# Two of eight token tiles through all experts on TensorE, six by gathers, with mixing and routing packed to run earlier

## The chip, the cores and the metric

One core of one Trainium2 chip runs the whole program. The metric is the device time of one execution in microseconds; the value of a kernel is the median of its runs. The five engines that appear are TensorE (PE, with its weight loads as PEld), VectorE (DVE), ScalarE (ACT), GpSimd (POOL) and SyncE (SP, which only issues transfers here). Each engine runs its own instruction list in order and waits on semaphores.

## The reference, cut to what matters

A model layer on 1024 tokens of width 1024, with 128 lead rows in front (112 of them padding): nine tiles of 128 rows, of which eight give an output. All data is fp32.

```python
n = rmsnorm(h, norm_mix_g);  proj = n @ w_in                      # 1024 -> 3080
ym = mlstm_mixer(...)      # 4 heads, a state carried from tile to tile
ys = stick_breaking_mixer(...)  # 8 heads, each tile against all earlier tiles
h = h + concat(ym, ys) @ w_out
n = rmsnorm(h, norm_ffn_g)
# peer_ffn, for each block of 128 tokens:
q = (xt @ w_query).reshape(T, 8, 2, 128)
s = einsum('thpc,pnc->thpn', q, sub_keys)
sv, si = top_k(s, 16)                       # per head and half
fv, fi = top_k(sv0[:, None] + sv1[None, :], 16)
eidx = si0 * 128 + si1 at fi;  g = softmax(fv)          # 8 x 16 of 16384 experts
act = gelu(einsum('td,thkd->thk', xt, expert_u[eidx]))
h = h + einsum('thk,thkd->td', g * act, expert_v[eidx])
out = rmsnorm(h, norm_final_g)
```

The last part decides the time: each token names 128 experts, and each expert is one row of 4 KB in expert_u and one in expert_v. Both tables together hold 134 MB.

## The kernel before, in words

First the nine tiles are projected one after the other (`ORDER`, six units of 512 columns each), while tile 1 is mixed between them (`MIXED_AT`); w_query is folded with the sub keys into `w_score`. The projections of all tiles go to DRAM.

Then comes one long loop over slots, the same loop on each engine, written with 128 slots to a tile (`SLOTS`), eight heads `G` of 16 slots. In a slot:

- POOL gathers by indirect DMA one row of expert_u per token (`gather_u`, 128 rows of 4 KB, 0.52 MB) into a ring of `RING_U` = 7 buffers, and one row of expert_v for the head before (`gather_v`) into a ring of `RING_V` = 10. They alternate in one list. `gather_u(n)` waits until DVE has done dot n-7; `gather_v` waits for the sum that frees its buffer.
- DVE takes the dot product of the rows with the tokens (`dot`, line 1398), which lie in PSUM (`xs`; the first `AHEAD` = 3 dots of a tile read a copy in `xs_ahead`).
- Every fourth slot PE sums four rows' worth of expert_v with weights (`sum_set`), 16 recorded matmuls on four column groups, five sets behind the slot (`V_LAG`).
- Once for 16 slots a head is routed: PE `scores` (8 matmuls of 256 columns) at slot 4 of the head, DVE's seven steps of top-k and index work in slots 8 to 14 (`routing`), PE and ACT turning the indices in slot 15. Heads are routed two heads ahead of their gathers (`ROUTE`).
- Tile T+1 is mixed while tile T is gathered (`mixing`): a head part in slots 0 to 20; then a block per earlier tile of `period(M)` slots, in the order PE `z`, ACT `ln_z` (six activations), DVE `make_sp`, PE `s`, ACT `exp_a`, PE `av`, next `z`; then `w_out`, the norm and its transpose from slot 71 (`TAIL_AT`). The period is 8 slots for tiles up to 5 and 5 slots for tile 8.

Since all engines walk the same slots in order, an engine that waits in a slot holds back everything behind it. At a tile's end DVE adds the residual and normalises, SP stores the tile.

Of the kernel before, what the change touches and what calls it, by code (L numbers as in the profile page):

```python
# [45 lines left out]
RING_U = 7  # L46
SET = 4
RING_V = 10
V_SETS = -(-RING_V // SET)
HEADS = LAST * PH  # L50
# [10 lines left out]
AHEAD_AT = TAIL_AT + 26  # L61
OUT_AT = TAIL_AT + 2
FIRST_SLOT = (ROUTE + 1) * TOPK
FOLDS_AFTER = {118: (8, 20), 127: (20, 32)}
# [17 lines left out]
FILLS = 11  # L82
# [19 lines left out]

def period(M):

    return min(8, (TAIL_AT - BLOCKS_AT) // (M + 1))

# [11 lines left out]
def slots(T):  # L118

    return SLOTS if T <= LAST else 2 * TOPK  # L120


# [10 lines left out]


def counted(n):

    return min(max(n, 0), HEADS)


def states_before(I, o):  # L140

    return 1 + min(I // PH + (I % PH * TOPK + o > 12), LAST)
# [40 lines left out]
def program(nc, xT, xn_in, w_in, w_gates, w_out, w_queryT, sub_t, mlstm_w, gain_cols,  # L183
            gate_bias, expert_u, expert_v, out):
    with ExitStack() as ctx:
# [9 lines left out]
        top_dram = nc.dram_tensor("top_dram", (MH, TILES * P), F32).ap()  # L195

# [86 lines left out]
        square_out = at(0, 1024)  # L283
        hx = at(2048, 1024)

        y = [sb(f"y{i}", [P, D]) for i in range(2)]
        n2T = sb("n2T", [P, KC, P])
        kept = [sb(f"kept{i}", [P, 2 * MIX]) for i in range(1, KEPT)]
# [5 lines left out]
        idx_v = sb("idx_v", [P, PH, TOPK], I32)  # L294
        gate = sb("gate", [P, KEPT_HEADS, TOPK])
        gate_sum = [sb(f"gate_sum{i}", [P, PH]) for i in range(2)]
        gate_inv = [sb(f"gate_inv{i}", [P, PH]) for i in range(2)]
        dots = sb("dots", [P, KEPT_HEADS * TOPK])
# [36 lines left out]
        yss2 = small[:, 36:38]  # L335
        srt = sb("srt", [P, 2, TOPK])
        sri = sb("sri", [P, 2, TOPK], U32)
        rest = sb("rest", [P, 256])
        graw = rest[:, 0:TILES * 2 * MH].rearrange("p (t g) -> p t g", t=TILES)
        cand = sb("cand", [P, TOPK, TOPK])  # L340
# [5 lines left out]
        iota16 = sb("iota16", [P, TOPK])  # L346
        iota_i = sb("iota_i", [P, TOPK], I32)
# [19 lines left out]
        def b2(i):  # L367
            return bank[i][:, 0:2 * (MD + 1)].rearrange("p (h e) -> p h e", h=2)


        consts_in, late_in, gain_rows_ready = sem("consts_in"), sem("late_in"), sem("gain_rows_ready")
        fill = sem("fill")
# [8 lines left out]
        staged_act, staged_dve = sem("staged_act"), sem("staged_dve")  # L381
# [17 lines left out]
        hh_done, dstate_done, inter_ready, state_ready = (  # L399
            sem("hh_done"), sem("dstate_done"), sem("inter_ready"), sem("state_ready"))  # L400
# [8 lines left out]
        osq_ready, oss_ready, ors_ready, on_ready, onT_done, ys_ready = (  # L409
            sem("osq_ready"), sem("oss_ready"), sem("ors_ready"), sem("on_ready"), sem("onT_done"), sem("ys_ready"))  # L410
        x_in, mixed, h_ready, hrs_ready, n2_ready, n2T_done, n2T_copied, ahead_ready, xs_ready = (
            sem("x_in"), sem("mixed"), sem("h_ready"), sem("hrs_ready"), sem("n2_ready"),
            sem("n2T_done"), sem("n2T_copied"), sem("ahead_ready"), sem("xs_ready"))
# [20 lines left out]
            sem("out_stored"))  # L434

# [43 lines left out]
        def _(sp):  # L479
# [9 lines left out]
            def store(T):  # L489

                sp.wait_ge(staged_act, T + 1)
# [74 lines left out]
            def store_y(T):  # L566
                sp.wait_ge(y_ready, T)
                sp.dma_start(out[(T - 1) * P:T * P, :], y[T % 2][:, :]).then_inc(out_stored, 16)
# [47 lines left out]
            sp.wait_ge(gates_ready, TILES)  # L616
            load_mix(2)
            if KEPT > 2:
                load_kept(2)
            else:  # L620
                load_kv(2, 0)
            for T in range(1, LAST + 2):
                M = T + 1
                if M <= LAST:
                    for i in range(1, M + 1):
                        if M - i >= KEPT:
                            load_kv(M, i)
                        else:
                            load_lead_v(M)
                    load_h(M)  # L630
                    if T >= 2:
                        store_y(T - 1)
                    if M < LAST:
                        load_mix(M + 1)
                        if M + 1 >= KEPT:
                            load_kv(M + 1, 0)
                elif T >= 2:
                    store_y(T - 1)
# [4 lines left out]
        def _(pool):  # L643
# [11 lines left out]
            pool.iota(iota_i[:, :], [[1, TOPK]], base=0, channel_multiplier=0)  # L655
            pool.memset(state[:, :, :], 0.0).then_inc(fill, 1)
            pool.wait_ge(fill, 1)
# [14 lines left out]
            pool.tensor_copy(iota16[:, :], iota_i[:, :]).then_inc(fills, 1)  # L672
# [20 lines left out]
            def gather_v(G, k):  # L693
# [4 lines left out]
                if n == 0 and c == 0:  # L698
# [7 lines left out]
                                        in_offset=bass.IndirectOffsetOnAxis(ap=idx_v[:, G % PH, col:col + 1], axis=0)  # L706
# [15 lines left out]
        def _(act):  # L722
# [39 lines left out]
            def project(T, n):  # L762
# [24 lines left out]
                if n == "vs":  # L787
                    act.wait_ge(unit_done["vs"], T + 1)
                    copy(slot(p, "vs"), projected(bank_of(T, n))).then_inc(unit_taken["vs"], 1)
                    act.wait_ge(unit_taken["vs"], T + 1)  # L790
                    act.sem_inc(staged_act, 1)
# [20 lines left out]
            def scale_inter(T):  # L812
                act.wait_ge(hh_done, T)

                wait(act, n2T_done, T - 1)
                for h in range(MH):
                    last = copy(inter[:, h, :], b2(6 + h // 2)[:, h % 2, :], now[:, 1, h:h + 1])
                last.then_inc(inter_ready, 1)
# [67 lines left out]
            def copy_ys(T):  # L886
                act.wait_ge(onT_done, T)
                for h in range(4):
                    last = copy(yT[:, 4 + h, :], b4(4)[:, h, :], sb_g[:, h:h + 1])
                last.then_inc(ys_ready, 1)  # L890
# [3 lines left out]
            def rs_h(T):  # L894
                act.wait_ge(h_ready, T)
                Lh.at(T - 1)
                Lh(nc.scalar.activation(square_out, y[T % 2][:, :], ACT.Square, accum_out=hss))
# [3 lines left out]
            def copy_n2T(T):  # L901
                act.wait_ge(n2T_done, T)

                wait(act, scores_done, PH * (T - 1))
                for k in range(KC):
# [3 lines left out]
            def exp_soft(G):  # L909

                T = tile_of_head(G)
                act.wait_ge(soft_in, G + 1)
                nc.scalar.activation(gate[:, G % KEPT_HEADS, :], best_h[:, :], ACT.Exp, bias=neg_top[:, :],  # L913
                                     accum_out=gate_sum[T % 2][:, G % PH:G % PH + 1]).then_inc(soft_exp, 1)

            def copy_idx_v(G):

                act.wait_ge(idx_v_done, G + 1)
                wait(act, summed_sets, SET * (G - PH + 1))
                copy(idx_v[:, G % PH, :], bank[7][:, 448:448 + TOPK]).then_inc(idx_v_ready, 1)  # L920

            def gelu(G):

                a = G % KEPT_HEADS * TOPK
                act.wait_ge(dotted, (G + 1) * TOPK)
                nc.scalar.activation(dots[:, a:a + TOPK], dots[:, a:a + TOPK], ACT.Gelu).then_inc(gelu_ready, 1)
                act.preload_act_table_set("natural_log_exp_and_others")
# [10 lines left out]
            def square_y(T):  # L938
# [3 lines left out]
                Ly(nc.scalar.activation(square_junk, y[T % 2][:, 0:512], ACT.Square, accum_out=yss2[:, 0:1]))  # L942
                nc.scalar.activation(square_junk, y[T % 2][:, 512:1024], ACT.Square,
# [7 lines left out]

            def mixing(M, n):
                if n == 5:
                    copy_qk(M)
                if n == 7:
                    exp_w(M)
                if n == 11:
                    scale_inter(M)
                if n == 13:
                    skip_m(M)  # L960
                if n == 17:
                    rstd_m(M)
                i, o = divmod(n - BLOCKS_AT, period(M))
# [5 lines left out]
                if n == TAIL_AT:  # L969
                    square_o(M)  # L970
                if n == TAIL_AT + 2:
                    rs_o(M)
                if n == TAIL_AT + 5:
                    copy_ys(M)
                if n == TAIL_AT + 15:
                    rs_h(M)
                if n == TAIL_AT + 24:
# [14 lines left out]
            for T in range(0, LAST + 2):  # L992
                for n in range(0 if T else FIRST_SLOT, slots(T)):
                    I, o = divmod(T * SLOTS + n, TOPK)
                    if o == 0 and 0 <= I - WEIGH < HEADS:
                        gelu(I - WEIGH)
                    if o == 3 and 0 <= I - WEIGH < HEADS:
                        copy_lw(I - WEIGH)
                    if o == 15 and 0 <= I - ROUTE < HEADS:
                        exp_soft(I - ROUTE)  # L1000
                        copy_idx_v(I - ROUTE)
                    if T >= 2:
                        if n == 18:
                            square_y(T - 1)
                        if n == 20:
                            rs_y(T - 1)
                    if 1 <= T < LAST:
                        mixing(T + 1, n)
                    if T == 0 and n in FOLDS_AFTER:
                        fold(*FOLDS_AFTER[n])  # L1010


        @block.vector
        def _(dve):
# [172 lines left out]
            def update_state(T):  # L1187
                dve.wait_ge(dstate_done, T + 1)
                for h in range(MH):
                    last = STT(state[:, h, :], state[:, h, :], now[:, 4, h:h + 1], b2(6 + h // 2)[:, h % 2, :],  # L1190
                               ALU.mult, ALU.add)
                last.then_inc(state_ready, 1)

            def add_parts(T):
# [5 lines left out]
                update_state(T)  # L1200
# [75 lines left out]
            def make_h2(T):  # L1276
                dve.wait_ge(mixed, T)
                dve.wait_ge(x_in, 16 * T)
                wait(dve, out_stored, 16 * (T - 2))
# [654 lines left out]
```

## Time and profile before

| | |
|---|---|
| time, median of 3 runs | 3260.89 us (3255.78 to 3264.34) |
| span of the profiled execution | 3523.4 us |
| time of the profiled execution beside its span | not shown apart from the span |
| PE / DVE / POOL / ACT busy | 62% / 62% / 55% / 18% |
| moved by DMA | 1156.71 MB, of which gathers 1073.87 MB |

The profiled execution is 262.5 us longer than the median of the timed runs. The share of busy time is an average over two different stretches: about 489 us of projection, and the slot loop behind it. In the digits by slice, 9 stands for 90% or more; PEclk is the share of TensorE's full clock that was granted. In the rows further down, (x...) is a number of instructions, and what stands in brackets after a row is the idle time of the engine before it and what ended it. A 512-column fp32 matmul is recorded as two matmuls.

### The profile page before, as it was taken

The numbers are of one execution on the slowest core, as the hardware profiler recorded it, in microseconds if no ns is written. First come the engines' busy times: TensorE is split into PE (matmuls) and PEld (weight loads), VectorE is DVE, ScalarE is ACT, GpSimd is POOL, SyncE is SP. The second block draws the span as 40 slices with busy tenths as digits, with TensorE's granted clock in tenths as the row PEclk, the third lists the DMA queues.
The fourth block names the chain that finished last, engine by engine and source line by source line (L and its number), as shares of the span: only waits on it lengthen the run. The fifth ranks groups of instructions, "written<-read, shape, count | busy, mean of one in ns | idle before, by whom it ended". The sixth has DMA issues, their size and how long they took to land.

```text
span 3523.4 us, 32706 instructions
## 1 busy us (share of the span) xinstructions
PE 2191.2 (62%) x10776; PEld 1123.3 (32%) x10776; DVE 2181.0 (62%) x5516; ACT 628.4 (18%) x1358; POOL 1939.1 (55%) x2079
## 2 busy tenths in 40 slices
PE   8999986455665456545775457646774577534433
PEld 6767762122322223212321233213421343211100
DVE  4544357665766675666666576667765666655753
ACT  1221132110211012111221032102311232101000
POOL 0000026666666665666666665666666656666665
PEclk9999997676777677766777687767887688776656
DMA  5211369999999999999999999999999999999998
GB/s 194 67 35 44 114 233 356 376 388 366 350 365 384 379 354 347 374 390 351 361 363 384 366 361 356 382 373 369 379 364 378 362 335 367 365 356 378 366 368 331
DMA packets 337952, 1156.71 MB, mean 328 GB/s; under 512 B 36404, under 2 KB 50424, under 8 KB 336760
## 3 DMA queue, kind: packets, MB, share of 16 engines
q0 software_dynamic: 294912, 1073.87, 80.2%
q1 hardware_dynamic: 42872, 80.75, 6.6%
q8 instruction: 86, 1.41, 0.2%
q14 instruction: 82, 0.67, 0.1%
HBM read 1136.64 MB, written 17.84 MB: 328 GB/s over the span
## 4 chain that ended last, share of the span: by engine, by line
PE 26%; POOL 20%; issue 16%; DVE 16%; another core or an unknown queue 14%; DMA 5%; ACT 2%; DVEq 0%; POOLq 0%; ACTq 0%
POOL work L705 10%; PE xs L1516 10%; POOL work L688 10%; DVE work L1398 7%; PE xs_ahead L1516 7%; PE acc L1516 6%; DMA work<-expert_u,chosen 4%; PE bank L1516 3%; DVE work L1024 1%; DVE cand L1016 1%; DMA work<-expert_v,idx_v 1%; DVE work L1016 1%; DVE rest L1298 1%; DVE sri L1307 1%
## 5 line engine op out<-in xcount | busy, mean ns | idle before, releaser
L1398 DVE CUSTOM_DVE_ANT_0 work<-work,xs 128x1024 f32<-128x1024 f32 x1003 | 1207.9, 1217 | 511.1 <-DMA work<-expert_u,chosen 322.6
L688 POOL DMA_INDIRECT work<-expert_u,chosen x1024 | 966.9, 944 | 856.1 <-DVE chosen L1024 469.6
L705 POOL DMA_INDIRECT work<-expert_v,idx_v x1024 | 967.3, 945 | 711.2 <-remote 292.8
L1516 PE MATMUL acc<-work,lw 128*32 128x512 f32 x4096 | 819.8, 857 | 579.2 <-DMA work<-expert_v,idx_v 279.6
L1516 PEld LDWEIGHTS acc<-work,lw 128*32 128x32 f32 x4096 | 148.5, 137 | 1017.7 <-issue 565.5
L1516 PE MATMUL bank<-weights,n2T 128*128 128x256 f32 x1024 | 254.0, 403 | 0.0
L1516 PE MATMUL bank<-which_eight,c_spread 128*128 128x16 f32 x128 | 34.5, 348 | 332.7 <-DVE c_spread L1016 176.4
L1516 PEld LDWEIGHTS bank<-weights,n2T 128*128 128x128 f32 x1024 | 201.4, 202 | 106.6 <-issue 79.6
L1516 PE MATMUL xs<-work,weights 128*128 128x128 f32 x1664 | 195.4, 279 | 0.0
L1516 PE MATMUL xs_ahead<-work,neg_tri 128*128 128x512 f32 (+1 forms) x176 | 129.5, 826 | 105.2 <-DVE work L1024 46.9
L1516 PEld LDWEIGHTS xs<-work,weights 128*128 128x128 f32 x1664 | 191.7, 195 | 1.4 <-issue 1.3
L1516 PE MATMUL xs<-weights,work 128*128 128x512 f32 x416 | 183.1, 594 | 0.0
L1516 PEld LDWEIGHTS bank<-which_eight,c_spread 128*128 128x128 f32 x128 | 28.5, 276 | 385.1 <-DVE c_spread L1016 207.9
L913 ACT ACTIVATE gate<-best_h,neg_top 128x16 f32<-128x16 f32 x64 | 19.3, 302 | 738.8 <-issue 382.8
L1024 DVE SCALAR_TENSOR_TENSOR work<-xs_ahead,work 128x512 f32<-128x512 f32 (+1 forms) x88 | 56.7, 684 | 146.5 <-ACT work L863 111.3
L1294 DVE MAX8 srt<-bank 128x8 f32<-128x128 f32 x128 | 31.6, 288 | 170.7 <-remote 150.6
L1516 PE MATMUL xs_ahead<-weights,work 128*128 128x512 f32 x256 | 122.8, 622 | 3.5 <-issue 3.3
L856 ACT ACTIVATE work<-xs_ahead 128x512 f32<-128x512 f32 (+1 forms) x88 | 50.3, 593 | 407.7 <-remote 218.9
L1516 PE MATMUL xs_ahead<-work 64*128 64x128 f32 (+2 forms) x704 | 90.4, 307 | 43.9 <-DVEq L1323 38.9
L1516 PE MATMUL bank<-work 128*128 128x64 f32 (+2 forms) x776 | 101.7, 284 | 16.0 <-issue 8.4
L1516 PEld LDWEIGHTS bank<-work 128*128 128x128 f32 (+1 forms) x776 | 96.5, 198 | 44.9 <-issue 44.0
L1516 PEld LDWEIGHTS xs<-weights,work 128*128 128x128 f32 x416 | 77.6, 190 | 91.2 <-issue 91.1
(203 smaller groups left out, 2412.9 us busy)
## 6 DMA issues: line engine op xcount, KB each, us to landing
work<-kv_dram SPq DMA_DIRECT2D x72, 256.0 KB
work<-expert_u,chosen POOLq DMA_INDIRECT x1024
work<-expert_v,idx_v POOLq DMA_INDIRECT x1024
weights<-w_in SPq DMA_DIRECT2D x6, 2048.0 KB, 17.2
mix_dram<-work SPq DMA_DIRECT2D x8, 1024.0 KB, 4.1
weights<-w_queryT SPq DMA_DIRECT2D x4, 2048.0 KB, 7.8
work<-xT SPq DMA_DIRECT2D x9, 512.0 KB, 7.1
kv_dram<-work SPq DMA_DIRECT2D x9, 512.0 KB, 5.9
```

What stands on the lines that cost most here:

```text
L688: pool.indirect_dma_start(out=ring_u[:, s, :], out_offset=None, in_=expert_u, in_offset=bass.IndirectOffsetOnAxis(ap=chosen[:, G % KEPT_HE ...
L705: pool.indirect_dma_start(out=ring_v[:, e % RING_V, :], out_offset=None, in_=expert_v, in_offset=bass.IndirectOffsetOnAxis(ap=idx_v[:, G % ...
L856: last = nc.scalar.activation(zl[hg][0:m, :], bank[4 + hg][0:m, :], ACT.Abs)
L913: nc.scalar.activation(gate[:, G % KEPT_HEADS, :], best_h[:, :], ACT.Exp, bias=neg_top[:, :], accum_out=gate_sum[T % 2][:, G % PH:G % PH + ...
L1016: return nc.vector.tensor_tensor(out_, a, b, op)
L1024: return nc.vector.scalar_tensor_tensor(out=out_, in0=a, scalar=s, in1=b, op0=op0, op1=op1)
L1294: last = nc.vector.max(values[:, 0:8], src)
L1298: last = nc.vector.match_replace(spare, values[:, 0:8], src, LOWEST)
L1307: last = nc.vector.max_index(indices[:, 8:16], values[:, 8:16], spare)
L1398: nc.vector.tensor_tensor_reduce(s, s, rows[:, :, :].rearrange("p a b -> p (a b)"), 1.0, 0.0, ALU.mult, ALU.add, dots[:, d:d + 1]).then_in ...
L1516: return nc.tensor.matmul(out_, lhsT, rhs, start=start, stop=stop, skip_group_check=True)
```

## The change

Six tiles (`GATHERED`) stay with gathers. For the last two tiles (256 tokens), the gate weights are laid out as a matrix G over all 16384 experts, and the experts are applied as dense matmuls in 128 blocks of 128 experts: `dot_dense`, gelu, times G, `sum_dense`.

- **Shorter slot list.** Slots run from -16 to 800; 768 of them carry a gather pair. `RING_U` goes from 7 to 6, `RING_V` from 10 to 9, and 28 heads of indices are kept instead of 4.
- **Denser mixing and routing.** A head is routed in a window of 8 slots (`WINDOW`) instead of 16, with DVE's first step two slots behind the scores instead of four; mixing and routing of all eight tiles end at slot 446 and 510 instead of near the end. `MIX_FROM` and `ROUTE_FROM` give each tile 64 to 72 slots for both. The head part of mixing takes 13 slots instead of 20, the tail 14 instead of 25.
- **G.** From slot 514, one step for each of 64 slots: DVE writes two one-hot matrices of 128x512 (`build`, three 512-column operations), PE multiplies them for four tokens (`make_g`), ACT copies (`copy_g`). Half of G goes to DRAM and is read back in chunks, the other half stays.
- **Dense blocks.** From slot 580, 130 positions over 204 slots, between the gathers of slots 580 to 767.
- **Moved around.** The residual h and the normalised rows go through DRAM (`h_dram`, `n2_dram`), loaded back by ACT's queue; the `xs_ahead` copy and its three dots go, the rows of tiles 5 and 6 are copied to SBUF, the final gain is loaded instead of transposed. `update_state` moves one step later. expert_u comes in a second layout `expert_ut`, transposed within each block, prepared outside the kernel.

```diff
-RING_U = 7
+RING_U = 6
-RING_V = 10
+RING_V = 9
+GATHERED = LAST - 2
+HEADS = GATHERED * PH
-BLOCKS_AT, TAIL_AT = 21, 71
-STREAM, WEIGH, ROUTE = PH, PH + 1, PH - 2
-KEPT_HEADS = 4
-AHEAD = 3
+KEPT_HEADS = 28
+DOT_HEADS = 4
+FIRST_SLOT, END_SLOT = -TOPK, HEADS * TOPK + 32
+WINDOW = 8
+ROUTE_FROM = {1: -18, 2: 46, 3: 110, 4: 174, 5: 238, 6: 302, 7: 374, 8: 446}
+MIX_FROM = {2: 0, 3: 46, 4: 110, 5: 174, 6: 238, 7: 302, 8: 374}
+DENSE = 2
+G_TOKENS = 4
+G_STEPS = DENSE * P // G_TOKENS
+TURN_G_AT = 513
+BUILD_AT = TURN_G_AT + 1
+DENSE_AT, DENSE_SLOTS = BUILD_AT + G_STEPS + 2, 204
+EXPERT_BLOCKS = NKEY
+LAG_O = 2
+POSITIONS = EXPERT_BLOCKS + LAG_O
+RING_D, RING_W, RING_G, CHUNK_G = 4, 4, 2, 4
...
+            def load_block(b):                                  # SP
+                if b == 0:
+                    sp.wait_ge(g_stored, TOPS_STORED + 32)
+                wait(sp, dot_d_done, b - RING_D + 1)
+                sp.dma_start(ut_ring[:, b % RING_D, :], expert_ut[b]).then_inc(ut_in[b % RING_D], 16)
+                if b % CHUNK_G == 0:
...
+                wait(sp, sum_d_done, b - RING_D + 1)
+                sp.dma_start(ev_ring[:, b % RING_D, :], expert_v[b * P:(b + 1) * P, :]).then_inc(ev_in[b % RING_D], 16)
...
+            def build(n):                                       # DVE
...
+                TT(one_hot_i[:, n % 2, :, :], ti, steps, ALU.is_equal)
+                Lp(TT(one_hot_j[n % 2], tj, steps, ALU.is_equal))
+                TT(one_hot_j[n % 2], one_hot_j[n % 2], tg, ALU.mult).then_inc(one_hot_ready, 1)
...
+            def weigh_dense(b):
...
+                TT(streamed_w, streamed_w, g_ring[:, c % RING_G, :, a:a + P // 2], ALU.mult)
+                TT(kept_w, kept_w, g_kept[b // 64][:, b % 64 * P:(b % 64 + 1) * P], ALU.mult).then_inc(w_d_ready, 1)
...
+            def dot_dense(b):                                   # PE
...
+                wait(pe, gelu_d_ready, b)
+                for k in range(KC):
+                    last = mm(bank[6][:, 0:2 * P], ut_ring[:, b % RING_D, k * P:(k + 1) * P], x2T[:, k, :], k == 0, k == KC - 1)
+                last.then_inc(dot_d_done, 1)
+
+            def sum_dense(b):
...
+                for q in range(DENSE):
+                    for i in range(2):
+                        last = mm(out_d[q][:, i, :], w_ring[:, b % RING_W, q * P:(q + 1) * P],
+                                  ev_ring[:, b % RING_D, 512 * i:512 * i + 512], b == 0, b == EXPERT_BLOCKS - 1)
...
-            for T in range(0, LAST + 2):
-                for n in range(0 if T else FIRST_SLOT, slots(T)):
+            for at_ in range(FIRST_SLOT, END_SLOT):             # PE; the other engines alike
...
+                if at_ % SET == 0 and 0 <= v < SETS:
+                    sum_set(v)
...
+                for R in routed_at(at_, 0):
+                    scores(R)
+                for M, m in mixing_at(at_):
+                    mixing(M, m)
...
+                if 0 <= at_ - BUILD_AT < G_STEPS:
+                    make_g(at_ - BUILD_AT)
+                for k in positions_at(at_):
+                    if k < EXPERT_BLOCKS:
+                        dot_dense(k)
+                    if k >= LAG_O:
+                        sum_dense(k - LAG_O)
```

## Rows read from the trace of the kernel before

**Rows 1.** The profile's page: the span in 40 slices of 88 us.
```profile
PEclk9999997676777677766777687767887688776656
DMA  5211369999999999999999999999999999999998
GB/s 194 67 35 44 114 233 356 376 388 366 350 365 384 379 354 347 374 390 351 361 363 384 366 361 356 382 373 369 379 364 378 362 335 367 365 356 378 366 368 331
```

**Rows 2.** Stretches: all engines; then granted clock, DMA share, GB/s.
```profile
core 0: us, PE busy (x) PEld busy (x) DVE busy (x) ACT busy (x) POOL busy (x), PEclk, DMA share, GB/s
300.00:400.00 100.00, 100.00 (x698) 82.61 (x697) 50.30 (x122) 13.94 (x35) 0.00 (x0) 1.00 0.20 71
489.00:544.00 55.00, 32.47 (x218) 28.69 (x221) 41.04 (x113) 20.01 (x50) 28.97 (x31) 0.74 0.88 312
1500.00:1550.00 50.00, 26.03 (x115) 10.12 (x115) 34.97 (x91) 6.11 (x17) 33.76 (x36) 0.67 1.02 407
2738.00:3125.00 387.00, 241.47 (x1163) 119.15 (x1159) 256.90 (x649) 86.13 (x178) 241.37 (x256) 0.76 0.96 359
2803.00:2963.00 160.00, 127.16 (x634) 68.69 (x627) 107.98 (x259) 54.02 (x94) 93.81 (x99) 0.84 0.92 345
3040.00:3125.00 85.00, 36.39 (x178) 13.66 (x178) 56.04 (x146) 9.97 (x24) 55.52 (x60) 0.68 0.98 368
489.00:3487.00 2998.00, 1702.62 (x7942) 770.93 (x7941) 1955.74 (x4959) 538.26 (x1137) 1916.16 (x2029) 0.73 0.97 366
```

**Rows 3.** The same stretches, the dots alone (line 1398; two records each).
```profile
2738.00:3125.00 387.00, 154.51 (x256) 0.76 0.96 359
2803.00:2963.00 160.00, 60.39 (x101) 0.84 0.92 345
3040.00:3125.00 85.00, 39.23 (x66) 0.68 0.98 368
489.00:3487.00 2998.00, 1239.06 (x2046) 0.73 0.97 366
```

**Rows 4.** The profile's page: DMA queues, packets, MB, share of 16 engines.
```profile
q0 software_dynamic: 294912, 1073.87, 80.2%
q1 hardware_dynamic: 42872, 80.75, 6.6%
```

**Rows 5.** Tensor engine in order of time: start, length; projection, then a block stretch.
```profile
124.84 7.03 PE L1516 MATMUL xs<-weights,work 128*128 128x512 f32 x16
...
2856.01 1.93 PE L1516 MATMUL acc<-work,lw 128*32 128x512 f32 x16
2857.87 3.72 PE L1516 MATMUL bank<-weights,n2T 128*128 128x256 f32 x16
```

**Rows 6.** Vector engine in order of time, one block of tile 8's mixing.
```profile
2850.26 1.28 DVE L1024 SCALAR_TENSOR_TENSOR work<-xs_ahead,work 128x512 f32<-128x512 f32 x2
...
2856.12 1.29 DVE L1016 TENSOR_TENSOR work<-work 128x512 f32<-128x512 f32 x2 [2.24 <-PE xs_ahead L1516]
...
2858.60 1.22 DVE L1398 CUSTOM_DVE_ANT_0 work<-work,xs 128x1024 f32<-128x1024 f32 x1
...
2859.74 1.22 DVE L1398 CUSTOM_DVE_ANT_0 work<-work,xs 128x1024 f32<-128x1024 f32 x1
...
2870.84 1.30 DVE L1024 SCALAR_TENSOR_TENSOR work<-xs_ahead,work 128x512 f32<-128x512 f32 x2 [9.88 <-ACT work L863]
```

**Rows 7.** GpSimd in order of time, two gathers.
```profile
2860.96 0.94 POOL L688 DMA_INDIRECT work<-expert_u,chosen  x1 [0.30 <-DVE dots L1398]
2862.20 0.94 POOL L705 DMA_INDIRECT work<-expert_v,idx_v  x1 [0.30 <-issue]
```

**Rows 8.** The end of the span in order of time.
```profile
3515.56 1.23 DVE L1016 TENSOR_TENSOR y<-acc,y 128x1024 f32<-128x1024 f32 x1 [26.29 <-PE acc L1516]
...
3520.39 0.33 SPq L568 DMA_DIRECT2D out<-y  x1
```

**Rows 9.** The profile's page, groups of instructions: the dots and their idle time.
```profile
L1398 DVE CUSTOM_DVE_ANT_0 work<-work,xs 128x1024 f32<-128x1024 f32 x1003 | 1207.9, 1217 | 511.1 <-DMA work<-expert_u,chosen 322.6
```

More of the change, by code:

```diff
@@ L616, in _ @@
             sp.wait_ge(gates_ready, TILES)
+            store_h(1)
             load_mix(2)
[L618 to L638, printed above, removed]
+            load_kv(2, 0)
+            for M in range(2, TILES):
+                for i in range(1, M + 1):
+                    if M - i >= KEPT:
+                        load_kv(M, i)
+                    else:
+                        load_lead_v(M)
+                load_h(M)
+                if M < LAST:
+                    load_mix(M + 1)
+                    load_kv(M + 1, 0)
+                store_h(M)
+                store_n2T(M)
+            load_x2T(0)
+            load_x2T(1)
+            store_g(0)
+            store_g(1)
+            for b in range(EXPERT_BLOCKS):
+                load_block(b)
+            for q in range(DENSE):
+                load_h_dense(q)
+            for q in range(DENSE):
+                store_dense(q)
             sp.wait_ge(out_stored, 16 * LAST)
@@ L815, in scale_inter @@
                 wait(act, n2T_done, T - 1)
+                wait(act, h_stored, 16 * (T - 1))
                 for h in range(MH):
-                    last = copy(inter[:, h, :], b2(6 + h // 2)[:, h % 2, :], now[:, 1, h:h + 1])
+                    last = copy(inter[:, h, :], of_state(h), now[:, 1, h:h + 1])
                 last.then_inc(inter_ready, 1)
@@ new lines, in copy_turned, with copy_g @@
+            def copy_turned(q):
+                act.wait_ge(turned_done, LAST + q + 1)
+                copy(turned[:, q, :, :], bank[4 + q][:, 0:3 * P].rearrange("p (c t) -> p c t", c=3)).then_inc(turned_copied, 1)
+            def copy_g(n):
+                q, b = divmod(n, G_STEPS // 2)
+                src = bank[4 + n % 3][:, :].rearrange("p (t i) -> p t i", t=G_TOKENS)
+                act.wait_ge(g_done, FOLDED + n + 1)
+                if n == 0:
+                    act.wait_ge(mixed, LAST)
+                    act.wait_ge(scores_done, ROUTED)
+                if q == 0:
+                    h, t = divmod(b * G_TOKENS, P // 2)
+                    copy(g_stage[h].rearrange("p (i t) -> p t i", t=P // 2)[:, t:t + G_TOKENS, :], src).then_inc(g_copied, 1)
+                else:
+                    if b == 0:
+                        act.wait_ge(g_stored, TOPS_STORED + 16)
+                    t = b * G_TOKENS
+                    for h in range(2):
+                        last = copy(g_kept[h].rearrange("p (i t) -> p t i", t=P)[:, t:t + G_TOKENS, :],
+                                    src[:, :, h * 64:(h + 1) * 64])
+                    last.then_inc(g_copied, 1)
@@ L990, in _ @@
                     copy_idx_v(0)
-            for T in range(0, LAST + 2):
-                for n in range(0 if T else FIRST_SLOT, slots(T)):
[L994 to L1010, printed above, removed]
+            for s in range(FIRST_SLOT, END_SLOT):
+                T, n = tile_and_slot(s)
+                G, o = divmod(s, TOPK)
+                if o == 0 and 1 <= G <= HEADS:
+                    gelu(G - 1, s < TURN_G_AT)
+                if o == 3 and 1 <= G <= HEADS:
+                    copy_lw(G - 1)
+                for R in routed_at(s, 7):
+                    exp_soft(R)
+                for R in routed_at(s, 8):
+                    if R < HEADS:
+                        copy_idx_v(R)
+                if 2 <= T <= GATHERED + 1:
+                    if n == 18:
+                        square_y(T - 1)
+                    if n == 20:
+                        rs_y(T - 1)
+                    if n == 24:
+                        store_y(T - 1)
+                if 2 <= T < GATHERED and n == 4:
+                    load_gain(T)
+                if 1 <= T < GATHERED - 1 and n == SLOTS - 40:
+                    load_n2T(T + 1)
+                if 1 <= T <= GATHERED and n == 48:
+                    load_residual(T)
+                if T == GATHERED - 1:
+                    if n == 0:
+                        copy_rows(T)
+                    if n == 30:
+                        load_n2T(T + 1)
+                    if n == 36:
+                        copy_rows(T + 1)
+                        load_gain(T + 1)
+                for M, m in mixing_at(s):
+                    mixing(M, m)
+                if s in FOLDS_AFTER:
+                    fold(*FOLDS_AFTER[s])
+                if s == TURN_G_AT:
+                    for q in range(DENSE):
+                        copy_turned(q)
+                if 0 <= s - BUILD_AT < G_STEPS:
+                    copy_g(s - BUILD_AT)
+                for k in positions_at(s):
+                    if k < EXPERT_BLOCKS:
+                        gelu_dense(k)
@@ L1013, in _ @@
+            for q in range(DENSE):
+                square_dense(q)
+                rs_dense(q)
         @block.vector
@@ new lines, in build @@
+            def build(n):
+                q, b = divmod(n, G_STEPS // 2)
+                if n == 0:
+                    dve.wait_ge(turned_copied, LAST + DENSE)
+                    dve.wait_ge(qk_done, TILES)
+                    dve.wait_ge(hh_done, LAST)
+                if n >= 2:
+                    dve.wait_ge(g_done, FOLDED + n - 1)
+                ti, tj, tg = (wide(turned[:, q, c, b * G_TOKENS:(b + 1) * G_TOKENS], [P, G_TOKENS, NKEY]) for c in range(3))
+                steps = iota[:, :].unsqueeze(1).broadcast_to([P, G_TOKENS, NKEY])
+                TT(one_hot_i[:, n % 2, :, :], ti, steps, ALU.is_equal)
+                Lp(TT(one_hot_j[n % 2], tj, steps, ALU.is_equal))
+                TT(one_hot_j[n % 2], one_hot_j[n % 2], tg, ALU.mult).then_inc(one_hot_ready, 1)
@@ new lines, in _ @@
+            for s in range(FIRST_SLOT, END_SLOT):
+                T, n = tile_and_slot(s)
+                G, o = divmod(s, TOPK)
+                if 0 <= G < HEADS:
+                    dot(G, o)
+                if o == 1 and 1 <= G <= HEADS:
+                    weigh(G - 1)
+                if s == route_from(0) + 9:
+                    routing(0, 9)
+                for q in range(2, 10):
+                    for R in routed_at(s, q):
+                        routing(R, q)
+                if 2 <= T <= GATHERED + 1:
+                    if n == 17:
+                        add_residual(T - 1)
+                    if n == 19:
+                        sum_squares(T - 1)
+                    if n == 22:
+                        make_out(T - 1)
+                for M, m in mixing_at(s):
+                    mixing(M, m)
+                if s == TURN_G_AT - 1:
+                    gates_dense()
+                if 0 <= s - BUILD_AT < G_STEPS:
+                    build(s - BUILD_AT)
+                for k in positions_at(s):
+                    if 1 <= k <= EXPERT_BLOCKS:
+                        weigh_dense(k - 1)
@@ L1513, in _ @@
+            for q in range(DENSE):
+                add_dense(q)
+            for q in range(DENSE):
+                out_dense(q)
         @block.tensor
```

573 lines of the change are left out of this document (357 added, 216 removed).

## Prediction

> **What bounds the kernel now.** Read the slices first: PE is at the full clock and DMA nearly idle for five slices, then DMA stands at 9 to the end while the granted clock falls to 6 to 8 tenths [rows 1]. So there are two stages. In the projection PE is busy 100 of 100 us at clock 1.00 [rows 2]. From 489 to 3487 us it is the slot loop: 2046 records of line 1398, two to a dot, are 1023 slots in 2998 us, or 2.93 us a slot [rows 3], with the DMA share at 0.97 while DVE is busy 1956 us and POOL 1916 us of it [rows 2]. The loop is bound by DMA: the gathers alone take 80.2% of 3523.4 us, 2826 us, or 2.76 us for each of 1024 slots; the other queue takes 6.6%, 233 us, for 80.75 MB [rows 4].
>
> Two things stand close behind. POOL issues a gather each 1.24 us (2860.96 to 2862.20), so 2.48 us a slot [rows 7]. And in the blocks of tile 8 the chain through three engines shows: DVE waits 9.88 us for ACT, and one block of five slots lasts 2870.84 - 2850.26 = 20.6 us [rows 6]. Over those blocks (50 slots, 160 us) a slot takes 3.2 us and DMA drops to 0.92 [rows 2, 3].
>
> **Profiled and timed.** The profiled execution has 3523.4 us, the median of the runs is 3260.9, 262.5 less. In the projection PE is 100% busy and the DMA share 0.20 [rows 2]: longer transfers have nothing to stretch there. So I put the 262.5 us in the DMA-bound loop; that is an assumption, and rival C drops it. Timed, it has 2998 - 262.5 = 2736 us, factor 0.912, 2.67 us a slot. I sum in both measures.
>
> **The change part by part.**
>
> *Projection.* Nothing of weight changes up to the first dot: 489 us.
>
> *Slots 0 to 510, the price of DMA.* A slot's gathers stay at 2.76 us. The other traffic, spread over 1024 slots before, now falls here, with round trips added. Counted in the code: 18 MB of keys and values, 7 of mixing inputs, 4 of x, 8 of stored h and rows, 5 of them read back, 2 of outputs, 44 MB; at 80.75 MB for 233 us 127 us, 0.25 a slot. (2.76 + 0.25)/0.97 = 3.10 us profiled, 2.83 timed. That is the floor by DMA, about 0.16 timed above the 2.67 of before.
>
> *Slots 0 to 446, the price of the denser lists.* From 3040 to 3125 there is routing and no mixing: DVE is busy 56.04 us, 39.23 of it dots, in 33 slots [rows 2, 3]. The rest, 16.8 us, is two heads, 8.15 us a head. From 2738 to 3125 (128 slots, tile 8's mixing and eight heads) the rest is 256.90 - 154.51 = 102.4 us; less 8 x 8.15, mixing is 37 us. Dots follow each other at 1.14 us [rows 6]. In the new list a slot of tile 8 has 1.14 + 8.15/8 + 37/72 = 2.67 us for DVE; lighter tiles, in 64 slots, about 2.5 to 2.6. So DVE's own work comes to 2.67 against DMA's 2.83, POOL's 2.48 and PE's: 241.5 us for 128 slots with one head in 16 and clock 0.76 [rows 2] becomes about 2.2 to 2.8 a slot, by the clock. Four engines within 15% of each other, walking in order with six to ten slots of slack, don't reach the largest of their sums. What they reach, the nearest rows say: at the loop's start, 489 to 544, the ring is full, 21 slots take 55 us, and DVE is 75% busy with DMA at 0.88; in tile 8's blocks DVE is at 67% and PE at 79% [rows 2]. At 75% a slot would take 3.55 us, at 100% DMA's 2.83 holds. Blocks of tiles 6 to 8 keep five slots, 3.2 us each before; each now has 5/8 of a head's scores on PE (3.72 us [rows 5]) instead of 5/16, 1.2 us, and twice the routing between its steps: 3.4 to 3.5 a slot in some 120 of 208 slots. I take 3.2 timed for the 446 slots (3.35 profiled), DVE at 83%, nearer to the block rows than to the floor: 1427 us. Slots 446 to 510 have routing alone and go at DMA's pace, 2.72: 174. Together 1601 timed, 1684 profiled; ends 446 x 2.85 + 64 x 2.67 = 1442 and 446 x 3.6 + 174 = 1780.
>
> The smaller rings (6 and 9) are in that value, at no price of their own: their cover is the landing within six slots, 17 us. If that fails it shows as DMA share below 0.9. The lost `xs_ahead` copy lets DVE wait for eight transposes at three tile starts, at most 10 us, also inside. A load that ACT now issues makes the activations behind it wait; the stores that it waits for are tens of slots old, so I take nothing.
>
> *What the Trainium skill would say here.* The row of 1500 to 1550 shows 407 GB/s, and 489 to 3487 shows 366 [rows 2]. "DMA: Bandwidth & Descriptors", section "Where 436 GB/s comes from", puts the limit of HBM for one core near 358 GB/s. By that, the 579 MB of slots 0 to 510 would need 1617 us, 3.17 a slot, and this stretch could not be faster than that however well the engines mesh; by the rows it can. The trace disagrees with the page, and I go by the rows.
>
> *Slots 510 to 580, G.* DVE gets three 512-column operations a slot. Two take 1.29 us [rows 6], so three 1.93; with the dot 1.14, a chain wait and weights, 3.3 us, over DMA's 2.83. 64 x 3.3 + 6 x 2.7 + 5 for turning = 232 us. Ends: 200 (DMA's pace, if DVE overlaps) and 245.
>
> *Slots 580 to 784, the dense blocks.* Per block 8 matmuls of 256 columns: 16 records, 3.72 us with the drain, 3.6 without [rows 5]. Then 4 of 512: 7.03/2 = 3.5. 7.1 us, times 128 = 909 us at full clock. Between them 51 weighted sums at 1.93 us [rows 5], 98. Three groups a block start after a semaphore, about 0.1 each: 38; twelve turned weights 4. Total 1050 us on PE, with nothing to hide it. Beside it DMA has 188 slots x 1.049 + 134.2 + 8.4 for G = 340 MB, 929 us even at the profiled 366 GB/s: less. DVE has 188 x 1.14 plus 256 small products, below 350 us, ACT one gelu of 256 a block. So PE bounds this stretch, and 188 gathers that would cost 188 x 2.67 = 502 us take twice that. The clock: PE is never idle here, as in the projection, where it was granted 1.00 [rows 2]; I take 1.00. Ends: 1010, and 1050/0.84 = 1250 at the clock of tile 8's blocks.
>
> *End.* From the last sum to the end there are 8 us before (3515.56 to 3523.4 [rows 8]); two tiles in turn make it 12.
>
> **Sum.** Timed: 489 + 1601 + 232 + 1050 + 12 = 3384 us. Profiled: 489 + 1684 + 235 + 1050 + 12 = 3470, below the profiled 3523 although the timed one is above 3261, since the dense stretch is not shortened when the profile is off. What is given back: 256 fewer slots are 683 us timed; the dense blocks take 1050 - 502 = 548 of it, and the denser lists 446 x (3.2 - 2.67) = 236, G and the extra traffic 55.
>
> **Rivals.**
> *A. The lists mesh.* Slack of six slots absorbs the waits, and slots 0 to 446 go at DMA's 2.85. For it: DVE idles 511 us ahead of dots now, 323 of it because rows are late [rows 9], and such waits vanish when another engine sets the pace. Against: 3.2 us in tile 8's blocks already. 489 + 1442 + 220 + 1050 + 12 = 3213 us, 1.5% faster: this is the rival of the other side. It decides at a mean of 2.92 us a slot over the first 510, where the total meets 3261.
> *B. The clock is not held.* Short waits for weights or landed rows let it fall in the dense stretch as it does in the loop. 489 + 1601 + 232 + 1250 + 12 = 3584. Against it, only that PE's list has no planned gap. Here "TensorE: Matmul & The Clock Gate" in the Trainium skill, section "What's actually happening", says that the array is throttled by default and released by activity, which is on the forecast's side; no row shows PE full and DMA full at once.
> *C. The profile's excess is everywhere.* Then the factor 3260.9/3523.4 applies to the whole 3470: 3212. The projection speaks against it: PE 100% busy, DMA 0.20 [rows 2]. Its weight is inside A's.
>
> **How the numbers follow.** Forecast, 3290 to 3480 for itself: 0.55. A and C: 0.28. B, or a first stretch at 3.5 a slot and more: 0.12. About break-even, 3250 to 3271: 0.05. A measurement can't tell less than 0.3%, 10 us, from no change. Faster 0.29, same 0.05, slower 0.66. The range takes in A's value and half of B's: 3180 to 3560; outside it lie the end of A near 3150 and the full price of B.
>
> **What would show it.** After: the first dot at 489 +- 5; dot 510 at 489 + 1684 profiled; in slots 0 to 446 DMA share of 0.88 to 0.93 and DVE about 80% busy; three 512-column operations a slot on DVE for 64 slots; then PE busy 95% or more at clock 1.00 with 7.1 us a block and DMA near 0.85. It is wrong if the first 510 slots go at DMA's share 0.97, if a block takes less than 7 us, or if PE in the dense stretch waits for DMA.

## The result: 5.3% slower, and the profile after

The changed kernel takes 3432.07 us (median, 3430.72 to 3434.21) against 3259.64 for the one before: ratio 1.0528, 95% interval 1.0513 to 1.0543. The forecast was 3384 within 3180 to 3560.

The profiled execution of the changed kernel has a span of 3429.9 us and is one of the timed ones (3431.62). The slices of its page answer to [rows 1]; a slice is 86 us.

```profile
PEclk9999996777877877877888976777999999999999
DMA  5201246898989989879889999999999999999984
GB/s 199 69 32 50 104 173 225 327 359 327 343 333 343 365 311 337 315 291 346 307 320 394 401 362 409 406 397 387 382 367 347 367 360 362 370 346 368 347 334 157
```

The reader is to see three stages where there were two. Behind the projection the DMA digits alternate between 7 and 9, at 291 to 365 GB/s, a stretch that moves less than the loop before; then come 362 to 409; and for the last twelve slices the clock is at its full level. The stretches in one view, all engines, as in [rows 2]:

```profile
492.00:669.00 177.00, 118.16 (x547) 76.40 (x547) 123.51 (x367) 43.53 (x108) 73.87 (x78) 0.75 0.70 247
1310.00:1802.00 492.00, 355.83 (x1686) 209.17 (x1687) 360.93 (x1035) 133.50 (x297) 259.93 (x273) 0.79 0.86 320
1802.00:2017.00 215.00, 167.53 (x894) 95.25 (x893) 185.12 (x505) 73.61 (x154) 133.65 (x142) 0.88 0.99 384
492.00:2017.00 1525.00, 1088.70 (x5279) 638.79 (x5280) 1172.94 (x3390) 410.52 (x934) 830.56 (x875) 0.80 0.88 329
2017.00:2189.00 172.00, 82.80 (x382) 34.21 (x380) 140.62 (x415) 15.44 (x32) 125.06 (x133) 0.70 1.03 406
2199.00:2415.00 216.00, 141.22 (x775) 87.70 (x773) 199.72 (x332) 74.70 (x115) 152.36 (x129) 0.75 1.00 389
2417.00:3430.00 1013.00, 989.87 (x3916) 601.76 (x3916) 294.49 (x668) 72.00 (x184) 383.04 (x388) 0.99 0.90 342
```

The dots alone in the packed stage, slots 0 to 446 (two records each, so 446 slots):

```profile
492.00:2017.00 1525.00, 544.95 (x892) 0.80 0.88 329
```

By these, slots 0 to 446 take 1525 us, 3.42 a slot, where the kernel before needs 2.67 (below); slots 446 to 510 take 172, 2.69 a slot; the 64 slots of G 216; the dense stretch to the end 1013. Within the packed stage the pace differs. The 72 slots in which tile 8 is mixed (1802 to 2017) go at 2.99 us with DMA at 0.99. The 136 slots of tiles 6 and 7 (1310 to 1802) take 3.62. Tile 2's 46 slots (492 to 669) take 3.85 with DMA at 0.70: `MIX_FROM` gives this tile 46 slots, not the 64 to 72 of the others.

In the dense stretch PE hardly rests (busy 990 of 1013 us). In order of time:

```profile
2605.23 3.62 PE L1835 MATMUL bank<-work,weights 128*128 128x256 f32 x16
2608.68 1.88 PE L1835 MATMUL xs_ahead<-weights,work 128*128 128x512 f32 x4
2610.40 1.88 PE L1835 MATMUL xs<-weights,work 128*128 128x512 f32 x4
2612.21 1.92 PE L1835 MATMUL acc<-work,lw 128*32 128x512 f32 x16
```

From one dot to the weighted sum that follows a block it is 6.98 us (2605.23 to 2612.21), in a stretch with clock 0.99, and no idle time stands behind a row.

What DVE and PE waited for in the packed stage, from the waits (total, times, longest):

```profile
DVE srt L1547 <- PE bank L1835: 142.4, 30, 10.6
DVE work L1277 <- PE bank L1835: 47.6, 6, 8.9
DVE work L1655 <- DMA work<-expert_u,chosen: 12.9, 7, 6.6
PE bank L1835 <- DVE c_spread L1272: 98.3, 33, 9.1
PE xs_ahead L1835 <- DVE work L1280: 60.4, 22, 7.7
PE bank L1835 <- ACT idx_v L866: 31.0, 46, 2.9
```

Before, DVE waited for gathered rows [rows 9]; now it hardly does (12.9 us). The largest wait is that of a head's first routing step for its scores, 142 us, and PE in turn waits 98 us for DVE's `c_spread`, the last step of the head before. The two point at each other. The last row is PE's scores waiting until ACT has copied the turned indices out of bank 7. The experiments start there.

### The profile page after: what moved, and what is told of

It is laid out like the page before. It is cut to its first block, busy times and chain, and to the rows that moved or that the text cites. A ratio compares the mean times of both kernels' runs of the same rounds, so it can differ in the third digit from the quotient of the medians.

```text
span 3429.9 us, 37705 instructions
## 1 busy us (share of the span) xinstructions
PE 2783.2 (81%) x13166; PEld 1718.1 (50%) x13166; DVE 2036.7 (59%) x5371; ACT 664.7 (19%) x1485; POOL 1509.7 (44%) x1567
## 4 chain that ended last, share of the span: by engine, by line
PE 60%; DVE 25%; issue 6%; DMA 5%; ACT 2%; POOL 2%; DVEq 0%; ACTq 0%; POOLq 0%
PE bank L1835 21%; PE xs L1835 17%; PE xs_ahead L1835 15%; DVE work L1655 9%; PE acc L1835 6%; DMA work<-expert_u,chosen 4%; DVE scratch L1272 2%; DVE scratch L1551 1%; DVE work L1280 1%; DVE work L1272 1%; DVE sri L1560 1%; DVE w_qk L1272 1%; POOL work L847 1%; DVE state L1272 1%; DMA work<-expert_v,idx_v 1%
## 5 line engine op out<-in xcount | busy, mean ns | idle before, releaser
L847 POOL DMA_INDIRECT work<-expert_v,idx_v x768 | 750.6, 977 | 1081.0 <-PE acc L1835 888.2
L830 POOL DMA_INDIRECT work<-expert_u,chosen x768 | 753.9, 982 | 789.4 <-DVE chosen L1280 469.3
L1655 DVE CUSTOM_DVE_ANT_0 work<-work,xs 128x1024 f32<-128x1024 f32 x512 | 622.0, 1216 | 81.1 <-DMA work<-expert_u,chosen 43.6
L1835 PE MATMUL acc<-work,lw 128*32 128x512 f32 x3072 | 441.3, 696 | 91.4 <-DMA work<-expert_v,idx_v 71.6
L1835 PE MATMUL bank<-work,weights 128*128 128x256 f32 x2048 | 468.3, 382 | 1.1 <-ACT work L1164 1.1
L1835 PEld LDWEIGHTS bank<-work,weights 128*128 128x128 f32 x2048 | 383.9, 190 | 124.2 <-issue 77.9
L1835 PE MATMUL xs<-weights,work 128*128 128x512 f32 x928 | 423.7, 593 | 0.0
L1835 PE MATMUL xs_ahead<-weights,work 128*128 128x512 f32 x768 | 371.1, 616 | 8.9 <-issue 8.9
L1655 DVE CUSTOM_DVE_ANT_0 work<-work 128x1024 f32<-128x1024 f32 x128 | 154.6, 1219 | 21.8 <-DMA work<-expert_u,chosen 18.6
L1655 DVE CUSTOM_DVE_ANT_0 work<-work,n2T 128x1024 f32<-128x1024 f32 x128 | 153.0, 1218 | 0.0
```

The costliest lines, as they stand in the source:

```text
L830: pool.indirect_dma_start(out=ring_u[:, s, :], out_offset=None, in_=expert_u, in_offset=bass.IndirectOffsetOnAxis(ap=chosen[:, G % KEPT_HE ...
L847: pool.indirect_dma_start(out=ring_v[:, e % RING_V, :], out_offset=None, in_=expert_v, in_offset=bass.IndirectOffsetOnAxis(ap=idx_v[:, G % ...
L1655: nc.vector.tensor_tensor_reduce(s, s, rows, 1.0, 0.0, ALU.mult, ALU.add, dots[:, d:d + 1]).then_inc(dotted, 1)
L1835: return nc.tensor.matmul(out_, lhsT, rhs, start=start, stop=stop, skip_group_check=True)
```

## The experiments

Eight programs were run in two groups of four, each group on one chip and timed beside the kernel before.

### The kernel before, once more

No edit.

> The kernel before, unchanged. Question: why does its profiled execution have a span of 3523 us when its timed runs have 3260, while the changed kernel's profiled execution (3430) equals its timed runs (3432). Theory (as in the prediction: the profile stretches DMA-bound work): the span is again above 3450. Rival (that one execution was slow by itself): the span is within 1% of 3260, and DMA packets of 4 KB take less than in the first profile.

3260.73 us, ratio 1.0002 (0.9991 to 1.0013). Its profiled span is 3258.3. The slices, the gathers' queue, the loop, DVE's largest wait in it, and two waits around the scores:

```profile
GB/s 209 72 34 52 86 148 357 408 407 409 409 408 408 409 405 408 398 407 405 406 403 407 403 402 377 375 409 408 403 398 409 409 377 408 409 409 410 410 409 321
q0 software_dynamic: 294912, 1073.87, 83.2%
489.00:3220.00 2731.00, 1613.33 (x7939) 740.74 (x7937) 1970.33 (x4954) 536.72 (x1137) 1919.98 (x2030) 0.75 1.02 402
DVE work L1398 <- DMA work<-expert_u,chosen: 626.5, 526, 3.0
PE bank L1516 <- DVE c_spread L1016: 203.3, 50, 6.3
DVE srt L1294 <- PE bank L1516: 3.9, 3, 2.5
```

The theory fell. A profile need not stretch this kernel: the execution on which the prediction rests was an exception, with 366 GB/s over its loop where this one has 402, and in none of the nine other profiles of this case is the span above the highest timed run of its kernel. The packets of the gathers took less here, as the rival said, but by little: 83.2% of 3258.3 us is 2711 us, against 2826 before, 4% less for the same 294912 packets. That is 115 of the 265 us; in the rest of the exception the DMA engines were less busy (share 0.97 of 2998 us against 1.02 of 2731), and its cause is open. The prediction's timed figure for the loop, 2736 us or 2.67 a slot, is what this run shows (2731). DMA is its bound: a share of 1.02, and DVE waits for rows. PE waits 203 us for `c_spread` in this kernel too, without a price: the turning stands five slots ahead of the next scores, and DVE waits only 3.9 us for scores.

### The turning of indices five slots later

```diff
+TURN_Q = 13
-                for R in routed_at(at_, WINDOW):            # PE; ACT's copy alike
+                for R in routed_at(at_, TURN_Q):
                     if R < HEADS:
                         turn_idx(R)
```

> The changed kernel with the turning of a head's indices on PE and their copy on ACT put five slots later (slot 13 of the head instead of 8), so that the next head's scores no longer wait for it in bank 7. Theory (bank 7 ties the heads of a tile into one serial chain: scores, seven DVE steps, turn, copy, next scores, 25 us for 8 slots): DVE's wait for scores, 142 us, and PE's for c_spread, 98 us, shrink; slots 0 to 446 fall from 1525 us to about 1430, the time from 3432 to about 3340. Rival (four nearly full engines in order, no single chain): the wait moves elsewhere, 3432 less 20 at most.

3306.73 us, ratio 1.0140 (1.0122 to 1.0158): 125 us less than the change as made. The packed stage, its slots of tiles 6 and 7, those of tile 8, and DVE's two largest waits between 492 and 1900 us:

```profile
492.00:1890.00 1398.00, 1056.39 (x5279) 616.15 (x5278) 1171.58 (x3390) 410.49 (x934) 831.99 (x875) 0.82 0.94 359
1244.00:1674.00 430.00, 334.85 (x1692) 195.26 (x1692) 359.88 (x1034) 133.39 (x297) 258.34 (x273) 0.84 0.96 365
1674.00:1890.00 216.00, 168.37 (x889) 94.90 (x889) 184.91 (x505) 73.65 (x154) 133.87 (x142) 0.87 0.99 382
DVE srt L1548 <- PE bank L1836: 57.8, 11, 10.4
DVE work L1656 <- DMA work<-expert_u,chosen: 30.7, 24, 6.4
```

The stage falls from 1525 to 1398 us, and the wait for scores from 142 to 58; PE's wait for `c_spread`, 98 us before, is no longer among its seven largest (the seventh is 22.4). All other stages stay within 2 us. So there was one serial chain: with windows of 8 slots the turning of head R (which needs DVE's last step) stood straight ahead of the scores of head R+1 (which DVE's first step needs) in PE's list. The changed kernel holds its own counter-check: heads of the two dense tiles have no indices to turn (`if R < HEADS`), so slots 374 to 446 are packed but have no such wait, and they take 215 us there and 216 here, while the 136 slots of tiles 6 and 7 fall from 492 to 430.

The expectation puts the chain down to bank 7, which the scores, the turned indices and the turned weights share, each waiting until the last is read. That part is not shown by itself. Of the waits that are gone, 98 us were PE's for `c_spread`, which its place in the list alone would bring, and 31 us were the scores' for ACT's copy out of the bank; together 129, where the stage gained 127. No run separates the two. The expected 3340 was too modest.

### Scores two slots earlier as well

```diff
                 for R in routed_at(at_, 0):
-                    scores(R)
+                    if R % PH == 0:
+                        scores(R)
+                for R in routed_at(at_, -2):
+                    if R % PH:
+                        scores(R)
```

> As late_turn, and the scores of heads 1 to 7 of each tile are issued two slots earlier, four slots ahead of DVE's first step as in the kernel before. Theory (chain through bank 7): another 30 to 50 us, about 3300. Rival (no single chain): within 20 us of late_turn, since PE then does the scores at the price of sums and mixing.

3318.67 us, ratio 1.0177 (1.0160 to 1.0195), 12 us slower than the run above, of which this one keeps the edit. The expected 3300 is missed. Tile 8's slots, then two of DVE's waits:

```profile
1668.00:1900.00 232.00, 177.11 (x883) 99.20 (x882) 184.68 (x506) 73.59 (x154) 133.49 (x142) 0.83 0.94 356
DVE work L1273 <- PE xs_ahead L1836: 60.8, 10, 9.0
DVE srt L1548 <- PE bank L1836: 12.9, 8, 3.6
```

The wait for scores did fall, from 58 to 13 us, but DVE's wait for PE's matmuls of the mixing rose from 26 to 61, and tile 8's slots went from 216 to 232. This is what the rival said: PE does the scores at the price of the mixing.

### Most of the dense matmuls left out

```diff
-                for k in range(KC):
-                    last = mm(..., k == 0, k == KC - 1)
+                for k in range(1):
+                    last = mm(..., True, True)
...
-                    for i in range(2):
+                    for i in range(2 if b in (0, EXPERT_BLOCKS - 1) else 1 - q):
```

> The changed kernel leaving out most of the dense matmuls: per block one of the eight of the dot, and one of the four of the sum; all loads, gelu and weighing stay. Theory (PE bounds slots 580 to 784): that stretch, 1013 us, becomes DMA-bound, 340 MB at 370 to 400 GB/s, 850 to 920 us, the time 3270 to 3350. Rival (the streams or the gathers bound it as much as PE): less than 30 us gained.

3301.35 us, 1.0126 (1.0105 to 1.0147). The dense stretch:

```profile
2419.00:3297.00 878.00, 419.09 (x1368) 139.52 (x1368) 299.46 (x666) 72.73 (x182) 388.87 (x387) 0.71 1.00 394
DVE work L1655 <- DMA work<-expert_u,chosen: 522.5, 187, 4.7
```

PE's work falls from 990 to 419 us, the stretch from 1013 to 878, and it is now DMA's (share 1.00; DVE waits for rows again). So PE bounds the stretch as built, and DMA stands 135 us behind it.

### Eight of 128 blocks

```diff
-EXPERT_BLOCKS = NKEY
+EXPERT_BLOCKS = 8
```

> The changed kernel with 8 of the 128 expert blocks, leaving out the other 120, loads and all; gathers, routing and G as they are. It gives the whole price of the dense blocks. Theory (188 gather slots go at DMA's 2.67 us once PE is free): from the start of the stretch to the end about 520 us instead of 1013, time about 2940. So the blocks cost some 490 us where the two gathered tiles cost 683, and the change loses by its lists alone. Rival (gathers and sums bound the stretch for another reason, PE's sums or landing): above 600 us.

2972.01 us (two runs), ratio 0.9116 (0.9092 to 0.9141).

```profile
2417.00:2964.00 547.00, 237.86 (x1036) 72.21 (x1036) 250.81 (x428) 27.98 (x64) 387.70 (x388) 0.64 0.98 389
```

The stretch takes 547 us, so 120 blocks cost 466, less than the 683 of 256 gather slots at 2.67. Without what G and the packed stage cost, the dense tiles are a gain of some 217 us; the change loses by what makes room for them.

### The smaller rings on the kernel before

```diff
-RING_U = 7
+RING_U = 6
-RING_V = 10
+RING_V = 9
```

> The kernel before with the changed kernel's smaller rings, 6 and 9 buffers instead of 7 and 10. Theory (a ring of six slots covers the landing; DMA stays saturated at 409 GB/s): within 0.5% of 3260 us. Rival (the smaller rings are a part of what the first stretch lost): 1% or more slower, DMA share below 0.97.

3275.12 us, ratio 1.0051 (1.0034 to 1.0068); the DMA share of the loop stays at 1.02. Small, at the theory's edge: 15 us where DMA is the bound, and the profiled loop is 10 us longer (2741 us from 489 to 3230). What they cost in the packed stage was not tried.

### More work for DVE

```diff
+                for i in range(4):
+                    nc.vector.tensor_reduce(junk[:, i, :], scratch[:, 256:512].rearrange("p (a b) -> p a b", a=4), AX_X, ALU.add)
```

> late_turn with four more reductions of 256 elements on DVE in each head's routing, results unused: 1.6 us a head, 55 heads in slots 0 to 446, 90 us of DVE work. Theory (with the chain loosened, DVE's own 84% bounds the packed stretch): 75 to 90 us longer there. Rival (DVE has slack between rendezvous and a chain through PE and ACT sets the pace): less than 35 us.

3377.54 us, ratio 1.0354 (1.0336 to 1.0371), 71 us above late_turn, whose edit it keeps. The added operations alone in the packed stage (1466 us here, 216 records for 54 heads):

```profile
495.00:1961.00 1466.00, 75.48 (x216) 0.80 0.91 342
```

75.5 us were added and the stage grew by 68 (1398 to 1466), just under the expected 75 to 90 and far above the rival's 35. So DVE's routing steps lie on the path that sets the pace of the packed stage: 90% of what is put on them comes out as time, although DVE is "only" 84% busy. Its idle time stays as it was, 226 us before and 225 here (1398 less 1172, 1466 less 1241). Whether the pace is set by the whole of DVE's list or by what remains of a chain from head to head, which runs through the same steps, this run can't tell: the work was added inside the routing only.

### The dense sum in bf16

```diff
+        ev_half = take_dense(D).bitcast(BF16).rearrange("p (s n) -> p s n", s=2)
+            def cast_ev(b):                                     # ACT
+                act.wait_ge(ev_in[b % RING_D], ONE_BEFORE + 16 * (b // RING_D + 1))
+                wait(act, sum_d_done, b - 1)
+                copy(ev_half[:, b % 2, :], ev_ring[:, b % RING_D, :]).then_inc(squared, 1)
...
-                TT(kept_w, kept_w, g_kept...
+                TT(h[:, P:2 * P], kept_w, g_kept...
...
-                        last = mm(out_d[q][:, i, :], w_ring[...], ev_ring[...], ...
+                        last = mm(out_d[q][:, i, :], w_half[...], ev_half[...], ...
```

> late_turn with the dense sum in bf16: DVE writes the weights as bf16, ACT casts each block of expert_v (1024 elements, about 1.05 us, 134 us on an engine that was 7% busy there), PE multiplies in bf16. Dot, gathers and all else stay fp32. Theory (PE bounds the dense stretch, DMA stands at 881 us behind it): a 512-column matmul falls from 0.88 to about 0.22 us, 7.1 to 4.5 us a block; the stretch falls from 1012 to 880 us, the time from 3307 to about 3175, below the kernel before. Rival (casts and new waits on ACT hold PE): above 3260.

The edit of late_turn is in this run too. 3174.36 us, ratio 0.9734 (0.9718 to 0.9750): faster than both kernels. The dense stretch in two parts, and PE in order of time:

```profile
2293.00:3071.00 778.00, 642.30 (x2999) 424.84 (x3043) 278.21 (x618) 162.84 (x264) 368.31 (x367) 0.92 1.03 407
3071.00:3173.00 102.00, 72.67 (x363) 47.86 (x365) 24.14 (x53) 31.51 (x49) 19.96 (x21) 0.87 0.76 298
...
2605.87 3.62 PE L1847 MATMUL bank<-work,weights 128*128 128x256 f32 x16
2609.32 0.59 PE L1847 MATMUL xs_ahead<-work,picks_d 128*128 128x512 bf16 x2
2609.75 0.59 PE L1847 MATMUL xs<-work,picks_d 128*128 128x512 bf16 x2
```

The four 512-column matmuls take 0.87 us together (2609.32 to 2610.19) instead of 3.5, and the stretch 880 instead of 1013, with DMA at 407 GB/s: the same floor as with the matmuls left out.

## Why the prediction was right, and where it was not

Direction and range held, and the time was 48 us too low: two larger errors, 98 us too low for the packed stage and 49 too high for the dense stretch, partly cancel. The terms, against the changed kernel:

| stretch | forecast, timed | measured |
|---|---|---|
| to the first dot | 489 | 492.6 |
| slots 0 to 446 | 1427 | 1525 |
| slots 446 to 510 | 174 | 172 |
| slots 510 to 580, G | 232 | 228 |
| dense stretch and end | 1062 | 1013 |

*What bounds the kernel before*: DMA, as said. *Profiled and timed*: what the prediction makes of the difference does not hold, since no other profile is longer than its runs; the placing of the 262.5 us in the loop was right (2736 us, measured 2731), and the sum in timed measure was not hurt. The sum in profiled measure, 3470, has no meaning, and neither has rival C, which fell with the control run. The list of what is given back does not add up to the forecast: 3261 - 683 + 548 + 236 + 55 is 3417, not 3384, mainly because it leaves out that the kernel before has an end of its own behind its last slot, 38 us of the control run (3220 to 3258.3).

*Slots 0 to 446*: the step that failed by its size, 98 us, and in part by its mechanism. That the packed lists would not mesh was right (3.42 us a slot against DMA's 2.83). The prediction named the five-slot blocks of tiles 6 to 8 as the place and took 3.4 to 3.5 there. Tiles 6 and 7 went at 3.62, tile 8 at 2.99. It also took it that these blocks keep their five slots; by `period` the kernel before has seven for tile 6, six for tile 7 and five for tile 8 alone. The place is each head's change-over: 127 of the 1525 us went when the turning moved by five slots, and tile 8's slots, which turn nothing, were not among them. The wait could be read in the code (`turn_idx` ahead of `scores` in PE's list, both behind `bank7_free`, and DVE's first step two slots behind the scores), and the prediction priced each engine's load but never followed the chain of one head. With the chain loosened, 3.13 a slot remain. The figure of 2.67 us of DVE work a slot was of the right size (1172 us busy in 446 slots is 2.63), and DVE is 84% busy then, where the prediction took 83%. So without the chain the stage would have had the forecast's value, 1398 against 1427. The 83% was a choice between rows at 67 and 75% and the floor by DMA; that it came out is partly luck.

*The rule on HBM.* The control run moves 402 GB/s over 2731 us, and so confirms the one row of 407 on which the prediction went against the page. The Trainium skill's 358 GB/s ("DMA: Bandwidth & Descriptors", "Where 436 GB/s comes from") is not a limit here.

*G*: 3.38 us a slot on the 3.3 forecast; DMA is full there as well (1.00), so which of the two binds is open.

*The dense stretch*: PE-bound at the full clock, as forecast (rival B fell: 0.99). PE's work is 990 us instead of 1050: a block takes 6.98 us instead of 7.1, and the 38 us for starts behind semaphores were not there. Behind the last sum (PE ends at 3408.7) there are 21 us instead of 12. The DMA share is 0.90, where 929 us of 1050 make 0.88. A block below 7 us was named as a sign of being wrong; by 0.02 us it came true and means nothing more.

*Rival A* would have needed 2.92 us a slot over the first 510 and got 3.33 (1697 us).

The account in timed measure: 3260 - 683 for 256 slots + 466 for the blocks + 446 x (3.42 - 2.67) = 335 for the packed stage + 64 x (3.38 - 2.67) = 45 for G = 3423 of 3432. The 466 are those of 120 blocks; the other eight and the ends are in the 9 us left over.

## What to carry to other kernels

When a schedule is packed, follow one item through every engine and every shared buffer, not only each engine's load: one small matmul that waits for a head's last step, put straight ahead of the next head's first, turned independent heads into a chain, and moving it by five slots gave back 125 us. A transfer-bound loop that is traded for TensorE work must be priced twice, for the work (here a gain of some 217 us, less 45 for G) and for the earlier schedule that it needs (here a larger loss, 335). And before a number is taken from one profiled execution, compare its span with the timed runs: where they differ by 8%, its rates are not those of the runs.

## What the runs showed of the hardware

- A loop of gathers of 4 KB rows by indirect DMA moved 402 GB/s over 2731 us, with many slices at 407 to 410; one execution of the same program moved only 366 over its loop. Its gather packets took 4% longer, which is less than half of the difference. Why is open.
- A matmul of 512 columns took 0.22 us in bf16 (2609.32 to 2610.19 in bf16_sum, four of them) and 0.88 in fp32, both at clock 1.00: a factor of four, for a cast on ScalarE, which was busy 72 of 1013 us.
- With TensorE busy 990 of 1013 us beside DMA at 0.90, the clock was granted at 0.99.
